# Four of sixteen modulation tiles summed by TensorE in columns, and the relative bias's rows stored after the modulation

**Profiler page.** The page is one execution under the profiler, slowest core; times in us unless marked ns, Lnnn a source line. Parts: engine busy times, 40 slices in busy tenths (PEclk is TensorE's granted clock), DMA queues, the critical chain, the costliest instruction groups (busy, mean ns, idle before and its releaser), DMA issues.

```text
span 1576.0 us, 22859 instructions
## 1 busy us (share of the span) xinstructions
PE 1516.6 (96%) x7331; PEld 1258.5 (80%) x7331; DVE 1333.4 (85%) x1490; ACT 1113.0 (71%) x1394; POOL 36.1 (2%) x47
## 2 busy tenths in 40 slices
PE   5999999999999998999999999999999999999996
PEld 3888778888788876888888888888888888888885
DVE  6888778878656767989989999999999999999996
ACT  2566544444455757788788788888888888888875
POOL 1000000000000001000000000000000000000100
PEclk9999899999989999999999999999999999999998
DMA  9976689999635437999999999999999999999990
GB/s 358 392 253 216 230 308 327 328 334 322 207 108 161 148 107 221 391 396 394 393 396 381 391 379 372 393 378 368 393 380 372 392 377 373 390 362 375 397 352 29
DMA packets 214308, 506.01 MB, mean 321 GB/s; under 512 B 16962, under 2 KB 17220, under 8 KB 214244
## 3 DMA queue, kind: packets, MB, share of 16 engines
q1 hardware_dynamic: 207072, 485.55, 84.8%
q0 software_dynamic: 4224, 13.75, 2.3%
q10 hardware_dynamic: 2948, 5.90, 1.0%
HBM read 498.05 MB, written 7.09 MB: 321 GB/s over the span
## 4 chain that ended last, share of the span: by engine, by line
PE 88%; DVE 6%; ACT 3%; issue 2%; DMA 1%; SPq 0%; DVEq 0%; ACTq 0%
PE PS L1574 27%; PE PS L1576 27%; PE PS L1575 27%; PE PS L1579 4%; PE PS L1902 2%; DVE w_lo L972 2%; DMA raw<-in_ada_w 1%; DVE area L1063 1%; PE PS L1604 1%; DVE area L1023 1%; ACT area L625 1%; ACT w_hi L559 1%; DVE grow L1023 0%; PE PS L1972 0%; ACT xn L575 0%
## 5 line engine op out<-in xcount | busy, mean ns | idle before, releaser
L972 DVE TENSOR_TENSOR w_lo<-raw,w_hi 128x1024 fp32r<-128x1024 f32 x604 | 722.2, 1222 | 127.3 <-ACT w_hi L559 111.8
L559 ACT ACTIVATE w_hi<-raw 128x1024 fp32r<-128x1024 f32 x604 | 630.0, 1058 | 237.5 <-PE PS L1576 227.8
L1574 PE MATMUL PS<-w_hi,hT_hi 128*128 128x512 f32 x1280 | 504.9, 394 | 9.9 <-DVE area L1063 5.4
L1576 PE MATMUL PS<-w_hi,hT_lo 128*128 128x512 f32 x1280 | 499.2, 390 | 0.0
L1575 PE MATMUL PS<-w_lo,hT_hi 128*128 128x512 f32 x1280 | 498.9, 390 | 0.0
L1574 PEld LDWEIGHTS PS<-w_hi,hT_hi 128*128 128x128 f32 x1280 | 241.0, 188 | 62.1 <-DVE area L1063 6.2
L972 DVE TENSOR_TENSOR w_lo<-area,w_hi 128x1024 fp32r<-128x1024 f32 x224 | 266.5, 1221 | 22.3 <-ACT w_hi L559 17.4
L1576 PEld LDWEIGHTS PS<-w_hi,hT_lo 128*128 128x128 f32 x1280 | 240.7, 188 | 50.7
L1575 PEld LDWEIGHTS PS<-w_lo,hT_hi 128*128 128x128 f32 x1280 | 240.8, 188 | 49.6 <-issue 1.1
L559 ACT ACTIVATE w_hi<-area 128x1024 fp32r<-128x1024 f32 x224 | 233.2, 1060 | 32.6 <-PE PS L1576 32.4
L1574 PE MATMUL PS<-w_hi,sT_hi 128*128 128x512 f32 x560 | 223.0, 398 | 0.9 <-DVE sT_lo L1298 0.9
(11 more groups left out here) (234 smaller groups left out, 1028.9 us busy)
## 6 DMA issues: line engine op xcount, KB each, us to landing
raw<-in_moe_w SPq DMA_DIRECT2D x448, 512.0 KB, 6.2
area<-in_moe_w SPq DMA_DIRECT2D x224, 512.0 KB, 6.2
raw<-in_ada_w SPq DMA_DIRECT2D x96, 512.0 KB, 5.5
raw<-in_ffn_w SPq DMA_DIRECT2D x84, 512.0 KB, 5.1
raw<-in_w_in SPq DMA_DIRECT2D x56, 512.0 KB, 5.2
raw<-in_w_out SPq DMA_DIRECT2D x16, 512.0 KB, 3.5
ye_rows_dram<-area ACTq DMA_DIRECT2D x8, 512.0 KB, 6.6
grow<-in_ada_b POOLq DMA_DIRECT2D x4, 512.0 KB, 7.1
```

What stands on the lines that cost most here:

```text
L559: nc.scalar.activation(w_hi[:, w % SPLIT, :], src, ACT.Copy).then_inc(sem("hi_ready"), 1)
L972: nc.vector.tensor_tensor(w_lo[:, w % SPLIT, :], src, w_hi[:, w % SPLIT, :], ALU.subtract).then_inc(sem("raw_used"), 1)
L1574: nc.tensor.matmul(dst, a_hi, b_hi, start=start, stop=False, skip_group_check=True)
L1576: return nc.tensor.matmul(dst, a_lo, b_hi, start=False, stop=stop, skip_group_check=True)
```

**Timings so far.**

- median of 3 runs: 1581.78 us (1575.76 to 1582.11)
- profiled execution, own time: 1577.81 us
- its span: 1576.0 us
- TensorE busy: 1516.6 us (96%)
- VectorE busy: 1333.4 us (85%)
- ScalarE busy: 1113.0 us (71%)
- moved by DMA: 506.01 MB, mean 321 GB/s

**Computes.**

```python
c_act = jax.nn.silu(c)                                  # (1, 1024)
for i in range(DEPTH):                                  # two layers
    mod = c_act @ ada_w[i] + ada_b[i]                   # (1, 1024) @ (1024, 6144)
    sh1, sc1, g1, sh2, sc2, g2 = jnp.split(mod, 6, axis=-1)
    h = rmsnorm(x, norm_g[i, 0]) * (1.0 + sc1[:, None]) + sh1[:, None]
    proj = h @ w_in[i]                                  # (256, 1024) @ (1024, 3592)
    ...
    a_out = diff_attention(..., dist_bias, ...)         # scores + bias[head, q - k], causal
    ...
dist_bias = rel_bias[t5_bucket(jnp.arange(S))].T        # one value for each head and distance
```

**Change tried.** TensorE takes the tiles 4, 6, 10 and 15 itself: for each, eight matmuls with 128 x 128 of the raw tile as weights and the tile's column of `cact` as the moving side, added in PSUM bank 1 to the columns of the sums (`tile_columns`, `summed_columns`). VectorE adds the other twelve. As `raw_used` counts in order and only VectorE raises it here, it releases a tile of TensorE's together with a later one of its own: 4 to 7 after tile 7, for which it waits for two tiles of TensorE, 10 to 12 after tile 12, for which it waits for three, and 15 with a memset. The two tokens are normalised after the tiles 3 and 4 instead of after tile 7. GpSimd's queue waits for `ada_taken` before it stores the bias's rows.

```diff
+PE_TILES = (4, 6, 10, 15)
+
+RELEASES = {5: (0, 0), 7: (4, 2), 11: (0, 0), 12: (3, 3)}
...
             pool.wait_ge(sem("bias_rows_copied"), 1)
+            pool.wait_ge(sem("ada_taken"), 4)
             pool.dma_start(scratch[:, :, :].rearrange("h p n -> p h n"), brows).then_inc(sem("bias_stored"), 16)
             pool.wait_ge(sem("bias_stored"), 16)
             for h in range(H):
                 skew = bass.AP(scratch, h * P * 384 + P - 1, [[383, P], [1, S]])
                 pool.dma_start(biasT[:, h, :], skew).then_inc(sem("bias_loaded"), 16)
 
-            pool.wait_ge(sem("ada_taken"), 4)
             gate_row_loads(0, 0, 0, 3)
...
             dve.wait_ge(sem("cact_ready"), 1)
-            for n in (0, 2):
-                for k in range(8):
-                    ada_sum(0, n, k)
-                    if (n, k) == (0, 1):
-                        relative_bias()
-                        lambda_sums()
-                if n == 0:
-                    for i in range(NT):
-                        normalise(i)
+            def first_sum(r):
+
+                n, k = 2 * (r // 8), r % 8
+                released, awaited = RELEASES.get(r, (1, 0))
+                dve.wait_ge(sem(f"raw_loaded{r % RAW}"), 16 * (r // RAW + 1))
+                if awaited:
+                    dve.wait_ge(sem("ada_summed"), awaited)
+                v = raw_slot(r, True)
+                if k == 0:
+                    ins = nc.vector.tensor_scalar(ada_at[n], v, cact[:, k:k + 1], None, ALU.mult)
+                else:
+                    ins = nc.vector.scalar_tensor_tensor(ada_at[n], v, cact[:, k:k + 1], ada_at[n], ALU.mult, ALU.add)
+                if released:
+                    ins.then_inc(sem("raw_used"), released)
+                    dve.wait_ge(sem("raw_used"), r + 1)
+                else:
+                    after(ins)
+
+            for r in range(16):
+                if r not in PE_TILES:
+                    first_sum(r)
+                if r == 1:
+                    relative_bias()
+                    lambda_sums()
+                if r in (3, 4):
+                    normalise(r - 3)
             dve.wait_ge(sem("cols_ready"), 1)
             dve.wait_ge(sem("ada_summed"), 4)
-            mod_columns(0, 0, 4, 5)
+            nc.vector.memset(small[:, 59:60], 0.0).then_inc(sem("raw_used"), 1)
+            mod_columns(0, 0, 4, 1)
             mod_scale(0, 0).then_inc(sem("ada_taken"), 4)
...
             pe.wait_ge(sem("bias_rows_copied"), 1)
+            def tile_columns(r):
+
+                pe.wait_ge(sem("cact_ready"), 1)
+                pe.wait_ge(sem(f"raw_loaded{r % RAW}"), 16 * (r // RAW + 1))
+                at = 8 * (r // 8)
+                for j in range(8):
+                    ins = mm(PS[:, 1, at + j:at + j + 1], raw_slot(r, True)[:, j * P:(j + 1) * P], cact[:, r % 8:r % 8 + 1],
+                             r == PE_TILES[0] and j == 0, r == PE_TILES[-1] and j == 7)
+                ins.then_inc(sem("ada_summed"), 1)
+
+            def summed_columns(n, last):
+
+                pe.wait_ge(sem("raw_used"), last + 1)
+                for j in range(8):
+                    mm(PS[:, 1, 4 * n + j:4 * n + j + 1], ada_at[n][:, j * P:(j + 1) * P], ones[:, 0:1], False, False)
+
+            tile_columns(PE_TILES[0])
+            keep_busy(1, 0)
             turn("xn_ready", (1, 2), FIRST_TURNED)
+            keep_busy(1, 0)
+            tile_columns(PE_TILES[1])
+            keep_busy(1, 0)
             pe.wait_ge(sem("rows_loaded"), 16 * 6)
             for t, n in ((0, 128), (1, 112), (2, 10)):
                 ins = nc.tensor.transpose(PS[:, 4, t * P:t * P + n], tabs[0:n, t, :], ident[0:n, 0:n])
             ins.then_inc(sem("cols_turned"), 1)
-            for n in (0, 1):
-                ada_reduce(n).then_inc(sem("ada_summed"), 1)
-            for k in (4, 5, 6):
-                pe.wait_ge(sem("raw_used"), RAW_AT[("ada", 0, 2), k] + 1)
+            for r in (8, 9):
+                pe.wait_ge(sem("raw_used"), r + 1)
                 keep_busy(1, 0)
-            for n in (2, 3):
-                ada_reduce(n).then_inc(sem("ada_summed"), 1)
+            tile_columns(PE_TILES[2])
+            keep_busy(1, 0)
+            summed_columns(0, 7)
+            keep_busy(1, 0)
+            for r in (12, 13):
+                pe.wait_ge(sem("raw_used"), r + 1)
+                keep_busy(1, 0)
+            summed_columns(2, 14)
+            tile_columns(PE_TILES[3])
             keep_busy(3, 0)
             mixer(0)
```

**After the run.** Run time went up by 0.76%.

| | before | after |
|---|---|---|
| median | 1578.99 us (6 runs) | 1591.53 us (6 runs, 1586.83 to 1594.94) |
| ratio after / before | | 1.0076, 95% interval 1.0063 to 1.0089 |
| profiled execution, own time | 1577.81 us | 1591.57 us |

A forecast was written before the change was run, and what follows sets the result against it. The first norm's modulation was taken to gate everything: VectorE ending 2 us later, then 1.84 us of columns, ending near 38.7 us instead of 37.9, 0.8 us lost, give or take 2. Forecast 1581 us against 1581.8, range 1574.5 to 1586.

The forecast's parts named there:

- The step that failed: Before the first projection: after VectorE's last sum near 37 us only eight summed columns and tile 15 remain, 1.84 us.
- VectorE held by TensorE's list: Modulation sums: VectorE may not add tile 7 before TensorE ends tile 6 at 27.8 us; it ends near 37 us.
- The price of a tile: TensorE's list before the first projection: 8 columns per tile, 1.8 us at the early pace; each filler 0.87 us.
- the fast pace at the end: TensorE's last columns before the first projection: eight summed columns and tile 15 together take 1.84 us, ending near 38.7 us.
- The prediction's strongest case for a faster kernel: Modulation: TensorE fast from tile 6, tiles some 3 us sooner, modulation 5 us earlier, 1574 us; faster by over 0.5%: 0.05.
- the handshake: Modulation sums: VectorE waits for TensorE's tile 6 before tile 7, and for tile 10 before tile 12; ends 2 us later.
- The bias rows: Moved behind the modulation: takes away at most 3.8 us of VectorE's tile waits; rows not needed before the attention scores.
- Passed on in full: From the modulation to the kernel's end: the modulation gates everything; in the strongest case all of its 5 us survives.

**Why the prediction was wrong.**

The measured cause first. In the first 50 us everything waits for the modulation. The four tiles moved to TensorE put it 11.6 us later (`modA` at 49.94 us instead of 38.32), and the kernel became 12 us slower (ratio 1.0076, 1.0063 to 1.0089). With all tiles back on VectorE and all other edits kept, the modulation was ready at 35.82 us and the ratio was 0.9986 (0.9976 to 0.9996): the moved tiles and what they brought with them cost 14 us, the rest of the change gained about 2.

The step that failed is the prediction's last one: that only 1.84 us of TensorE's work stand behind VectorE's last sum. They were 9.75 us, 39.73 to 49.48. The prediction had the last columns done at 38.7 us and they were done 10.8 us later. About 2.7 us of this are VectorE's later end (point 1), 5.9 us the rest of TensorE's list, which was left out (points 3 and 4), and 2.0 us the price of the last two pieces (point 2). About 5 us of the last two parts are the slow clock.

1. **VectorE held by TensorE's list: right in kind, wrong in size.** The prediction followed TensorE from 18.8 us through tile 4, a filler (a product that only keeps TensorE busy), the transposes of the tokens, a filler and tile 6, and saw that VectorE would be held before tile 7. That happened, at 29.4 us rather than 27.8; VectorE stood still for 9.80 us and ended at 39.7 us, not 37.

2. **The price of a tile: mis-sized by two.** The trace before shows 16 records of one-column products, the columns of a sum, in 3.58 us early and in 1.84 us later. The prediction took them for 16 columns and charged half of it to a tile, 1.8 us early and 0.92 at the fast pace. They are eight products, each being recorded twice. A tile in the changed kernel has 16 records and took 3.57, 1.84, 1.84 and 1.93 us. Likewise six filler records are three fillers: a filler took about 1.8 us early, two records, and was charged 0.87. At the end eight summed columns and tile 15 were charged 1.84 us "together"; they took 2.04 and 1.93 us, one after the other. That tile 7 began only 1.6 us later than foreseen hid the error, and this was luck: TensorE came to its fast pace during the transposes, between 25 and 26 us, where the 1.8 us for a tile and 0.87 us for a filler happen to be right.

3. **The step that failed: what stands behind VectorE's last sum.** The prediction let the last columns begin as soon as VectorE was done. But tile 10, the sum of the first half and four fillers stand in TensorE's list before them, 33.83 to 45.65 us, and VectorE, done at 39.73 us, waited 9.91 us. The kernel before shows a little of it already: its last columns began at 36.05 us, 1.3 us after VectorE's last sum, behind three fillers.

4. **Left out: the clock.** The prediction counted on the fast pace at the end. The granted clock was 0.50 (1.2 GHz) from 36 to 46 us. The first half's columns and three fillers took 8.5 us there and 4.6 us in the kernel with only two tiles on TensorE, where the clock read 1.00: about 4 us. A filler ahead of them took 1.6 us from start to start instead of 0.9, and the last two pieces 3.97 us instead of 3.68, so about 5 us in all, an estimate. Without them the modulation would have been ready near 45 us, still 9 us later than with none moved. So the clock isn't the main part, and a run agrees: with two tiles moved and the clock at 1.00 until 68 us the modulation was 8.8 us later than with none moved (ratio 1.0040, 1.0026 to 1.0055). The prediction's strongest case for a faster kernel, TensorE at its fast pace from tile 6 on, did come, up to 35 us, and the modulation was late all the same; 5 us off the 1581.8 us would besides have been 1576.8, not the 1574 it gave.

5. **Not the handshake alone.** The prediction saw the loss in VectorE's waits for tiles that TensorE sums. With VectorE freed from its waits before tiles 7 and 12, its last sum ended 3 us earlier and the kernel still had a ratio of 1.0056 (1.0039 to 1.0072): behind VectorE stood TensorE's own list, without a pause from 19.0 to 46.7 us. With two tiles moved the hold before tile 7 is the path (11.16 us of waiting, and the last columns start as soon as VectorE is done). With four both are there, and TensorE's list ends later: it reaches the last columns 5.9 us after VectorE is done.

6. **The bias rows: right.** Moving them didn't decide the time. Late rows alone gave 0.9994 (0.9984 to 1.0004), and putting them back early in the changed kernel gave 1.0080 (1.0063 to 1.0096), the same as with them late. The waits for tiles fell from 3.8 to 1.0 us, but to 1.1 us also with the rows stored early: while VectorE was held by TensorE, the tiles arrived.

7. **Passed on in full: right.** A shift of the modulation reached the end nearly one for one: against before, -2.5 us gave -2.2 (the ratio times 1579 us), -1.0 gave -0.9, +6.3 gave +6.3, +8.8 gave +8.8, +11.6 gave +12.0, +12.0 gave +12.6. Taking out seven fillers is the exception, +12.0 gave +9.3 (6.6 to 12.0); whether that is more than the spread of its four runs stays open.

**What to carry to other kernels.**

Before work is priced from a row, count what the code issues and divide by what the row counts; here one float32 product is two records, and the price per column was off by two. Before an engine's work is put right behind another's last instruction, go through its own list up to that point; here 5.9 us of it were in between. Sums of a 128 x 1,024 float32 tile cost TensorE 1.84 us at its fast and 3.57 us at its slow pace, VectorE 1.28 us: on these numbers such a move helps only where TensorE would otherwise stand still, not where its list is itself the path. And a release in order that ties one engine's counter to another's work can put the slower one's list on everybody's path: with two tiles moved, it held VectorE for 11.16 us.

**What the runs showed of the hardware.**

The granted clock in the records didn't tell TensorE's pace in this stretch. Before and after, 16 records took 3.58 and 3.57 us at a granted 1.00, and with seven fillers taken out they took 3.4 to 3.6 us all the way from 19 to 50 us, with 1.00 granted throughout. The Trainium skill, "TensorE: Matmul & The Clock Gate", section "Seeing it yourself", warns against fully trusting the trace's events of the clock; these runs agree, 3.41 us for 16 records at a granted 1.00 where others took 1.84.

The fall to 0.50 at 36 us came while TensorE was working without a pause, 3 us after pauses of 0.93 and 0.19 us. The kernel with two tiles moved had pauses of 0.94 and 0.19 us in the same place, and its clock stayed at 1.00 until 68 us; the kernel with VectorE freed had no pause there at all and fell at 38 us. Before the change the clock fell at 63 us, 2 us after a pause of 1.85 us; with all tiles back on VectorE the same pause, 1.86 us, was followed by no fall. The Trainium skill, the same page, section "What's actually happening", says that the clock is held down by default and that activity releases it. What the rows show of the rise agrees: the fast pace came in the changed kernel after tile 4, a filler and part of the transposes, and hadn't come by 50 us with seven fillers taken out. But the falls at 36 and 38 us came amid work, and no run shows why. What sets them stays open.
